# A mixer's attention heads: a packed rank-one correction in fixed PSUM banks becomes four small matmuls in rotating banks, and one weight unit moves

## Chip, core and metric

One core of one Trainium2 chip runs the whole program in one launch. The time is the device time of that core in microseconds; several executions are taken of each kernel and the median is given. One execution is also taken with the hardware profiler, which gives the trace.

## The reference, cut to what matters

Two decoder layers (model width 1024, 256 positions) and then one block with 16 experts. The part at hand is the forgetting attention (8 heads of 64) inside the parallel mixer of each of the two layers:

```
log_f = log_sigmoid(f_logit + b_f)
c = cumsum(log_f, axis=1).transpose(0, 2, 1)
logits = einsum('bhqd,bhkd->bhqk', qb, k) * scale + cb[..., None] - c[:, :, None, :]
p = softmax(where(key_pos <= q_pos, logits, -inf), axis=-1)
out = einsum('bhqk,bhkd->bhqd', p, v)
```

`cb` is c at the query's position: a number that is the same for all keys of one query row, so it leaves the softmax as it is. The mixer also holds a gated linear recurrence (lx, ly) and a retention with 4 heads (rq, rk, rv, rg); `w_out` joins the three. After it come cross attention to a memory (projections `w_ck`, `w_cv` of the memory, which depend on nothing in the layer) and a gated feed-forward.

## The kernel before, in words

**Weights in units.** The dense weights come in units of 1 MB: SP's queue loads one into W, ScalarE writes its high half as fp32r into WH (`high`, L953), VectorE the rest into WL (`low`, L1430), and TensorE multiplies in three passes (`mm3`: high x high, high x low, low x high). A projection unit is 48 matmuls of 256 columns, a `w_out` unit 24 of 512. ScalarE and VectorE work two units ahead (`unit`, `ahead`). Every engine runs its own program in order; semaphores join them.

**Order in a mixer (`mixer(l)` in each engine's program).** Projections lx, ly, q0, kk0, vv0; then `heads(i)` alternates with units: heads(0), q1, heads(1), kk1, heads(2), vv1, heads(3), rq, heads(4), rk, heads(5), rv, heads(6), rg, heads(7), first fill unit, heads(8), transposes tq and tk, second fill unit, heads(9), two retention scores (rs), w_out unit 1, retention products, w_out unit 2, w_out unit 0, the remaining fill units, w_out unit 3. `heads(i)` is three things on TensorE: `scores(i)`, `turned(i-1)` (three transposes of the probabilities, pt) and `values(i-2)` (O, two heads in one bank). VectorE takes the maxima of head i, then makes the low half of a unit, then the probabilities, and in every second head the low part of O in MXl (L1742), which frees O's bank. ScalarE makes a high half, then the exponentials (L1143), then copies pt out (L1150) and O's high part (L1156); behind that it copies out the projection (L1117 for kk, L1120 for vv). Generators (`beside`) put other work between: the forget chain, the recurrence, and in layer 0 the norm of the memory.

**Forget chain.** VectorE and ScalarE compute c for 8 heads in ZF (8 x 256). ScalarE writes the high part of -c to rows 0 to 7 of CN, a 72 x 256 tile in MXh, VectorE writes the low part to rows 64 to 71 (`forget`); rows 8 to 63 were set to zero. `scores(h)` adds -c to the logits with one matmul for each half of the queries: the stationary side is a column of ONE (a one in rows h and 64 + h, broadcast to 128 columns), the moving side is CN.

**PSUM banks.** Eight banks of 512 columns. PS 0 to 3 hold the output rows of w_out and of the other output projections; in the mixer, while they are free, scores(h) uses PS h mod 2 and turned(h) uses PS 2 + h mod 2, and each waits for the reader of two heads ago. PS 4 to 7 are a pool (`Banks`): `take` gives the next bank in turn, skipping those that a projection or an O holds, and TensorE waits until the earlier user of that bank has been read out (`freed`).

**Fill units.** `FILL` says which projections of the memory (k: w_ck, v: w_cv) stand where. `("post_mix", 0)` is the place behind layer 0's mixer, where TensorE otherwise waits for the two norms.

Of the kernel before, what the change touches and what calls it, by code (L numbers as in the profile page):

```python
# [136 lines left out]
class Units:  # L137
# [8 lines left out]
    def add(self, *unit):  # L146
# [6 lines left out]

FILL = {("mix", 0): (("k", 0), ("k", 1), ("k", 2), ("k", 3)), ("post_mix", 0): (("v", 0), ("v", 1), ("v", 2), ("v", 3)),
        ("post_cross", 0): (("k", 0), ("k", 1)), ("post_ffn", 0): (("k", 2), ("k", 3)),
        ("mix", 1): (("v", 0), ("v", 1), ("v", 2)), ("post_mix", 1): (("v", 3),), ("post_cross", 1): (), ("post_ffn", 1): ()}

# [40 lines left out]
def memory(nc, ctx):  # L200
# [66 lines left out]
    M.QR, M.KR, M.S1 = view(8192, 2, 256), view(8704, 2, 256), view(9216, 2, 256)  # L267
    M.R1, M.R2 = (v.rearrange("p (t h f) -> p t h f", t=2, h=4) for v in (M.DG, M.D2))
    M.ZF = [v[0:8, :] for v in (M.DG, M.D2, M.D3, M.JK[:, 0:256])]

    M.CN = M.MX[0][0:72, 6, :]

    M.ANG = M.S[:, 9216:9280].rearrange("p (t f) -> p t f", t=2)
    M.TURNS = M.S[:, 9280:9344].rearrange("p (t f) -> p t f", t=2)
# [30 lines left out]
def tensor_program(e, C):  # L305
# [147 lines left out]
    def mixer(l):  # L453
# [41 lines left out]

        def scores(h):
            c, po = h // 2, 64 * (h % 2)
            ps = PS[:, h % 2, :]
            if h >= 2:
                e.wait_ge(*at("sc_out", l, h - 2))  # L500
            elif l:
                e.wait_ge(*at("yfree", "ffn", l - 1, 0, h))
            if h % 4 == 0:
                e.wait_ge(*free("q", l, h // 4))
                e.wait_ge(*free("kk", l, h // 4))
            if h == 0:
                e.wait_ge(*at("forget", l))
                e.wait_ge(*at("one_hot"))
            one = M.ONE[0:72, h:h + 1].broadcast_to([72, 128])
            for t in range(2):  # L510
                o, nk = ps[:, 0:128] if t == 0 else ps[:, 128:384], 128 * (t + 1)
                mm(o, M.QT[po:po + 64, c, 128 * t:128 * t + 128], M.KT[po:po + 64, c, 0:nk], True, False)
                ins = mm(o, one, M.CN[:, 0:nk], False, True)
            ins.then_inc(*up("scores", l, h))

        def turned(h):
            P = M.PP[(12 * l + h) % 3]
            ps = PS[:, 2 + h % 2, :]
            if h >= 2:
                e.wait_ge(*at("pt_out", l, h - 2))  # L520
            elif l:
                e.wait_ge(*at("yfree", "ffn", l - 1, 1, h))
            e.wait_ge(*at("probs", l, h))
            for j in range(3):
                ins = e.transpose(ps[:, 128 * j:128 * j + 128], P[:, 128 * j:128 * j + 128], M.ID)
            ins.then_inc(*up("pt", l, h))

        def values(h):
            c, po, Q = h // 2, 64 * (h % 2), M.PQ[h % 2]
            ps = PS[:, 4 + C.banks.held[("o", l, c)], :] if h % 2 else take(("o", l, c), hold=True)  # L530
            e.wait_ge(*at("pt_out", l, h))
            if h % 4 == 0:
                e.wait_ge(*free("vv", l, h // 4))
            mm(ps[po:po + 64, 0:256], M.V[:, 0, 64 * h:64 * h + 64], Q[:, 0:256], True, False)
            mm(ps[po:po + 64, 128:256], M.V[:, 1, 64 * h:64 * h + 64], Q[:, 256:384], False, True).then_inc(*up("pv", l, h))
            if h % 2:
                drop(("o", l, c))
# [52 lines left out]
        if l == 0:  # L590
            beside.finish(memory)
            e.wait_ge(*free("turn", ("mem",), 6))
        f0, f1, *late = FILL[("mix", l)]
        fill(l, *f0)
        heads(8)
        e.wait_ge(*at("rot", l, 1, 1))
# [6 lines left out]
        ret_s(1)  # L603
        y = ("mix", l)
        e.wait_ge(*free("o", l, 1))
        for h in range(6, 8):
            e.wait_ge(*at("sc_out", l, h))
            e.wait_ge(*at("pt_out", l, h))
        out_unit("w_out", l, 1, y, start=True)
        beside.finish(rec)  # L610
        psY = two(take(("ry", l), hold=True))
        ret_v(0)
# [9 lines left out]
        beside.add(last)  # L622
        e.wait_ge(*at("lru", l))
        out_unit("w_out", l, 0, y)
        for u in late:
            fill(l, *u)
# [309 lines left out]
def scalar_program(e, C):  # L936
# [124 lines left out]
    def mixer(l):  # L1061
        ZF = M.ZF

        def forget():
            e.wait_ge(*at("wf", l))
            e.activation(M.FH, M.WF[:, :, :], ACT.Copy).then_inc(*up("forget_high", l))
            yield
            e.wait_ge(*free("fz", l))
            e.activation(ZF[1], ZF[0], ACT.Abs).then_inc(*step("act_step"))
            e.wait_ge(*now("act_step"))  # L1070
            e.activation(ZF[1], ZF[1], ACT.Exp, scale=-1.0).then_inc(*up("f_exp", l))
            yield
# [5 lines left out]
            e.wait_ge(*at("f_zero", l))  # L1078
            e.activation(M.CN[0:8, :], ZF[0], ACT.Copy, scale=-1.0).then_inc(*up("f_high", l))
            yield  # L1080

        def recurrence():
# [61 lines left out]
            ins.then_inc(*up("exp", l, h))  # L1144

        def turned(h):
            e.wait_ge(*at("pt", l, h))
            if h >= 2:
                e.wait_ge(*at("pv", l, h - 2))
            e.activation(M.PQ[h % 2][:, 0:384], PS[:, 2 + h % 2, 0:384], ACT.Copy).then_inc(*up("pt_out", l, h))  # L1150

        def values(h):
            if h % 2:
# [35 lines left out]
        f0, f1, *late = FILL[("mix", l)]  # L1189
        if l == 0:  # L1190
            beside.finish(memory)
        unit(heads, 7)
# [7 lines left out]
        last = retained()  # L1200
        beside.add(last)
        next(last)
        for u in late[:-1]:
            unit()
            fill_out(l, *u)
        unit()
        beside.finish(last)
        fill_out(l, *late[-1])
        unit()

    def cross(l):
# [190 lines left out]
def vector_program(e, C):  # L1402
# [216 lines left out]
    def mixer(l):  # L1619
        ZF = M.ZF  # L1620

        def forget():
            e.wait_ge(*at("forget_high", l))
            e.tensor_tensor(M.FL, M.WF[:, :, :], M.FH.bitcast(F32), ALU.subtract).then_inc(*up("forget_split", l))
            yield
            if l == 0:
                e.wait_ge(*at("cst"))
            else:
                e.wait_ge(*at("y", "ffn", 0))
# [12 lines left out]
            own()  # L1642
            e.tensor_tensor(ZF[3], ZF[3], ZF[2], ALU.add).then_inc(*step())
            own()
            stt(ZF[2], ZF[0], 0.0, ZF[3], ALU.min, ALU.subtract).then_inc(*step())
            yield
            own()
            e.tensor_tensor_scan(ZF[0], ZF[2], K["zero"][0:8, :].broadcast_to([8, 256]), 0.0, ALU.add, ALU.add).then_inc(*up("f_sum", l))
            e.wait_ge(*at("f_high", l))
            stt(M.CN[64:72, :], ZF[0], -1.0, M.CN[0:8, :].bitcast(F32), ALU.mult, ALU.subtract).then_inc(*up("forget", l))  # L1650
            yield

        def recurrence():
            e.wait_ge(*free("lx", l))
# [59 lines left out]

        def maxima(h):
            P, col = M.PP[(12 * l + h) % 3], 2 * h
            ps = PS[:, h % 2, :]
            e.wait_ge(*at("scores", l, h))
            if h >= 3:
                e.wait_ge(*at("pt", l, h - 3))  # L1720
# [3 lines left out]
            ins.then_inc(*up("sc_out", l, h))  # L1724
            e.wait_ge(*at("sc_out", l, h))
# [31 lines left out]
        def decayed(h):  # L1757
            P = M.PP[(12 * l + 8 + h) % 3]
            ps = full("rs", l, h)
            if h < 3:  # L1760
                e.wait_ge(*at("pt", l, h + 5))
# [51 lines left out]
        unit()  # L1813
        next(last)
        beside.add(last)
        for _ in FILL[("mix", l)][2:]:
            unit()
        beside.finish(last)
        unit()

# [575 lines left out]
```

## Time and profile before

| | |
|---|---|
| median of 3 runs | 2439.56 us (2438.62 to 2446.27) |
| profiled execution, its own time | 2446.27 us |
| its span, first to last instruction | 2444.5 us |
| mean granted TensorE clock | 0.861 |
| TensorE busy | 1869.2 us, 76% |
| VectorE busy | 813.5 us, 33% |
| ScalarE busy | 519.2 us, 21% |

The span leaves out 1.8 us around the instructions. In the profile an engine's row gives start, duration, engine, source line, operation, destination <- source tiles and a count; square brackets tell how long the engine sat idle before it and what ended that. PE is TensorE, PEld its weight loads, DVE VectorE, ACT ScalarE, SP SyncE. In tile names N, S and C are three large allocations that hold many tiles (C the constants, probabilities and their transposes; S queries, keys and values). The matmul helper is one line, L325, so matmuls are told apart by their tiles.

### The profile page before, as it was taken

What the parts mean: (1) busy time and instruction counts of PE and PEld (TensorE: products, weight loads), DVE (VectorE), ACT (ScalarE), POOL (GpSimd) and SP (SyncE); (2) the same over time, 40 slices, a digit from 0 to 9 for tenths busy, and PEclk for the clock granted to TensorE, in tenths of its full rate; (3) what the DMA queues carried; (4) which work ended last, traced back from release to release, by engine and by line L of the source; (5) the groups of instructions that cost most, each with busy time, mean ns of one, the idle gap of its engine ahead of it and who ended that gap; (6) DMA issues with size and microseconds to landing.
All of it is one profiled execution on the core that took longest, in us unless ns stands there. A gap on an engine that the chain in (4) does not pass through costs nothing.

```text
span 2444.5 us, 28941 instructions
## 1 busy us (share of the span) xinstructions
PE 1869.2 (76%) x12708; PEld 1217.9 (50%) x12708; DVE 813.5 (33%) x1269; ACT 519.2 (21%) x776; POOL 87.7 (4%) x140
## 2 busy tenths in 40 slices
PE   7989999999998999787766666666566666666665
PEld 7879899988787998776321111211121211122111
DVE  5645567766455667554100110011001100110012
ACT  5625433345344343332000000000000000000000
POOL 1200000011000000010000000000000000000000
PEclk9999999999999999867977876888788877887886
DMA  7334557663345677324999999999999999999996
GB/s 242 96 127 150 179 175 258 207 193 121 121 138 164 207 249 240 122 112 198 390 429 429 429 429 428 429 429 429 429 429 430 429 429 429 428 429 428 430 429 265
DMA packets 171068, 739.79 MB, mean 303 GB/s; under 512 B 6672, under 2 KB 133136, under 8 KB 146240
## 3 DMA queue, kind: packets, MB, share of 16 engines
q1 hardware_dynamic: 168592, 731.27, 75.2%
q0 software_dynamic: 2352, 6.69, 0.8%
q8 instruction: 100, 1.64, 0.3%
q14 instruction: 24, 0.20, 0.0%
HBM read 736.88 MB, written 1.05 MB: 302 GB/s over the span
## 4 chain that ended last, share of the span: by engine, by line
DMA 47%; PE 40%; DVE 7%; ACT 4%; issue 2%; POOL 0%; SPq 0%; DVEq 0%; ACTq 0%
PE PS L325 39%; DMA WB<-in_w_down 24%; DMA WB<-in_w_up 23%; DVE WL L1430 2%; ACT WH L953 2%; DMA W<-in_w_in 1%; DVE X L1425 1%; DVE C L1425 1%; DVE S L1425 1%; DVE C L1422 0%; DMA W<-in_w_ck 0%; DVE S L1497 0%; DVE T L1422 0%; ACT S L983 0%; ACT C L1318 0%
## 5 line engine op out<-in xcount | busy, mean ns | idle before, releaser
L325 PE MATMUL PS<-WB,XS 128*32 128x352 f32 x3072 | 365.2, 637 | 210.1 <-DMA WB<-in_w_up 122.6
L325 PE MATMUL PS<-WB,S 128*32 128x512 f32 x1408 | 269.6, 762 | 152.1 <-issue 77.7
L1430 DVE TENSOR_TENSOR WL<-W,WH 128x2048 fp32r<-128x2048 f32 x141 | 323.4, 2294 | 169.0 <-ACT WH L953 169.0
L325 PEld LDWEIGHTS PS<-WB,XS 128*32 128x32 f32 x3072 | 115.9, 141 | 456.8 <-issue 178.9
L1425 DVE SCALAR_TENSOR_TENSOR S<-S,PS 128x352 f32<-128x352 f32 (+1 forms) x110 | 63.3, 588 | 792.9 <-ACT S L1395 756.2
L325 PE MATMUL PS<-HTh,WH 128*128 128x256 f32 x1064 | 307.0, 289 | 8.4 <-DVE WL L1430 4.7
L953 ACT ACTIVATE WH<-W 128x2048 fp32r<-128x2048 f32 x141 | 269.0, 1908 | 205.0 <-PE PS L325 190.6
L325 PE MATMUL PS<-HTl,WH 128*128 128x256 f32 x1064 | 302.4, 284 | 0.0
L325 PE MATMUL PS<-HTh,WL 128*128 128x256 f32 x1064 | 302.2, 284 | 0.0
L325 PEld LDWEIGHTS PS<-WB,S 128*32 128x32 f32 x1408 | 71.7, 128 | 339.7 <-issue 224.7
L325 PEld LDWEIGHTS PS<-HTh,WH 128*128 128x128 f32 x1064 | 205.0, 193 | 10.6 <-DVE WL L1430 5.2
L325 PEld LDWEIGHTS PS<-HTl,WH 128*128 128x128 f32 x1064 | 205.2, 193 | 0.9
L325 PEld LDWEIGHTS PS<-HTh,WL 128*128 128x128 f32 x1064 | 205.2, 193 | 0.0
L1390 ACT ACTIVATE S<-PS 128x256 f32<-128x256 f32 x16 | 6.1, 384 | 852.8 <-PE PS L866 852.8
L325 PE MATMUL PS<-C,XS 128*32 128x352 f32 x1024 | 112.0, 593 | 69.4 <-DMA C<-in_w_up 37.9
L2112 DVE TENSOR_TENSOR N<-N,PS 128x512 f32<-128x512 f32 x60 | 41.3, 688 | 364.8 <-PE PS L325 364.8
L325 PE MATMUL PS<-WH,MXh 128*128 128x512 f32 x336 | 136.0, 405 | 2.0 <-issue 2.0
L325 PE MATMUL PS<-S 128*128 128x512 f32 (+3 forms) x288 | 105.6, 508 | 36.8 <-DVE S L2099 22.1
L325 PE MATMUL PS<-WL,MXh 128*128 128x512 f32 x336 | 133.3, 397 | 0.0
L325 PE MATMUL PS<-WH,MXl 128*128 128x512 f32 x336 | 133.1, 396 | 0.0
L325 PEld LDWEIGHTS PS<-C,XS 128*32 128x32 f32 x1024 | 36.7, 133 | 143.0 <-DMA C<-in_w_up 52.3
L325 PE MATMUL PS<-WH,HTh 128*128 128x256 f32 (+1 forms) x272 | 83.2, 306 | 15.9 <-DVE MXl L1742 7.8
(261 smaller groups left out, 2114.2 us busy)
## 6 DMA issues: line engine op xcount, KB each, us to landing
WB<-in_w_down SPq DMA_DIRECT2D x64, 2816.0 KB, 36.1
WB<-in_w_gate SPq DMA_DIRECT2D x48, 2816.0 KB, 35.9
WB<-in_w_up SPq DMA_DIRECT2D x48, 2816.0 KB, 35.9
C<-in_w_gate SPq DMA_DIRECT2D x16, 2816.0 KB, 36.5
C<-in_w_up SPq DMA_DIRECT2D x16, 2816.0 KB, 37.6
W<-in_w_in SPq DMA_DIRECT2D x31, 1024.0 KB, 6.7
S<-in_w_ada SPq DMA_DIRECT2D x24, 1024.0 KB, 5.3
W<-in_w_gate SPq DMA_DIRECT2D x22, 1024.0 KB, 7.9
```

Source lines behind the costliest of these rows:

```text
L325: return e.matmul(o, l, r, start=start, stop=stop, skip_group_check=True)
L953: e.activation(M.WH[m % 2][:, :], M.W[:, 2048 * (m % NW):2048 * (m % NW) + 2048], ACT.Copy).then_inc(*up("high", m))
L1390: e.activation(M.SG[ex % 2], ps[:, 0:256], ACT.Copy).then_inc(*freed("sg", ex))
L1425: return e.scalar_tensor_tensor(out=o, in0=a, scalar=s, in1=b, op0=o1, op1=o2)
L1430: e.tensor_tensor(M.WL[i][:, :], M.W[:, 2048 * (m % NW):2048 * (m % NW) + 2048], M.WH[i][:, :].bitcast(F32), ALU.subtract).then_inc(*up("l ...
L2112: e.tensor_tensor(o, o, ps, ALU.add).then_inc(*done_)
```

## The change

- `scores`: CN is now 8 x 256, as a pair (high and low) in MXl; a second pair CC in MXh holds +c. For each half of the queries there are four correction matmuls in place of one, with 8 rows each: for high and low, CC (stationary) times ones (moving), which adds c of the query, and ones times CN, which subtracts c of the key.
- `scores` and `turned` take their banks from the pool, by `take`, `full`, `free` and `freed`, and no longer PS 0 to 3.
- The forget chain: no zero fill; ScalarE copies +c's high part to CC, VectorE subtracts for the low part, waits for itself, writes -CC twice into CN and copies the 8 x 8 identity into ONE (which was built once at the start before, 64 rows twice).
- `FILL`: in layer 0 the unit k3 goes from the mixer to the head of post_mix, which then has five units; the code of the mixer handles exactly three fill units. Layer 1's lists are as they were.
- w_out's first unit waits for the earlier readers of PS 0 to 3 itself (in layer 1), not for the last scores and transposes.

```diff
-FILL = {("mix", 0): (("k", 0), ("k", 1), ("k", 2), ("k", 3)), ("post_mix", 0): (("v", 0), ("v", 1), ("v", 2), ("v", 3)),
+FILL = {("mix", 0): (("k", 0), ("k", 1), ("k", 2)), ("post_mix", 0): (("k", 3), ("v", 0), ("v", 1), ("v", 2), ("v", 3)),
...
-    M.CN = M.MX[0][0:72, 6, :]
+    M.CC, M.CN = [M.MX[0][0:8, 6 + i, :] for i in range(2)], [M.MX[1][0:8, 6 + i, :] for i in range(2)]
...
         def scores(h):
-            ps = PS[:, h % 2, :]
-            if h >= 2:
-                e.wait_ge(*at("sc_out", l, h - 2))
-            elif l:
-                e.wait_ge(*at("yfree", "ffn", l - 1, 0, h))
+            ps = take(("sc", l, h))
...
-            one = M.ONE[0:72, h:h + 1].broadcast_to([72, 128])
+            one = M.ONE[0:8, h:h + 1]
             for t in range(2):
                 o, nk = ps[:, 0:128] if t == 0 else ps[:, 128:384], 128 * (t + 1)
                 mm(o, M.QT[po:po + 64, c, 128 * t:128 * t + 128], M.KT[po:po + 64, c, 0:nk], True, False)
-                ins = mm(o, one, M.CN[:, 0:nk], False, True)
-            ins.then_inc(*up("scores", l, h))
+                for i in range(2):
+                    mm(o, M.CC[i][:, 128 * t:128 * t + 128], one.broadcast_to([8, nk]), False, False)
+                    ins = mm(o, one.broadcast_to([8, 128]), M.CN[i][:, 0:nk], False, i == 1)
+            ins.then_inc(*up("full", "sc", l, h))
...
         def turned(h):
-            ps = PS[:, 2 + h % 2, :]
-            if h >= 2:
-                e.wait_ge(*at("pt_out", l, h - 2))
-            elif l:
-                e.wait_ge(*at("yfree", "ffn", l - 1, 1, h))
+            ps = take(("pt", l, h))
...
-        for h in range(6, 8):
-            e.wait_ge(*at("sc_out", l, h))
-            e.wait_ge(*at("pt_out", l, h))
-        out_unit("w_out", l, 1, y, start=True)
+        out_unit("w_out", l, 1, y, of=None if l == 0 else ("ffn", l - 1), start=True)
...
-            ts(M.CN[0:64, :], M.CST[0:64, C_DEC:C_DEC + 256], 0.0, None, ALU.mult).then_inc(*up("f_zero", l))
...
             e.wait_ge(*at("f_high", l))
-            stt(M.CN[64:72, :], ZF[0], -1.0, M.CN[0:8, :].bitcast(F32), ALU.mult, ALU.subtract).then_inc(*up("forget", l))
-            yield
+            e.tensor_tensor(M.CC[1], ZF[0], M.CC[0].bitcast(F32), ALU.subtract).then_inc(*step())
+            yield
+            own()
+            for i in range(2):
+                ts(M.CN[i], M.CC[i].bitcast(F32), -1.0, None, ALU.mult)
+            e.tensor_copy(M.ONE[0:8, :], M.ID[0:8, 0:8]).then_inc(*up("forget", l))
```

## Rows read from the trace of the kernel before

**Rows 1.** The page: shares of the chain that ended last, by engine.
```profile
DMA 47%; PE 40%; DVE 7%; ACT 4%; issue 2%; POOL 0%; SPq 0%; DVEq 0%; ACTq 0%
```

**Rows 2.** Stages: us; busy PE, PEld, DVE, ACT, POOL; clock; DMA share; GB/s.
```profile
50.00:150.00 100.00, 88.56 (x600) 77.96 (x599) 61.87 (x141) 51.85 (x96) 14.22 (x14) 0.94 0.34 108
...
1200.00:2444.00 1244.00, 786.75 (x5362) 239.12 (x5362) 115.93 (x167) 28.88 (x69) 9.32 (x30) 0.79 0.99 421
```

**Rows 3.** TensorE in order of time: instructions ahead of which it sat idle.
```profile
53.26 0.46 PE L325 MATMUL PS<-S 64*128 64x128 f32 x2 [2.45 <-DVE MXh L1425]
...
89.94 0.55 PE L325 MATMUL PS<-WH,HTh 128*128 128x256 f32 x1 [3.89 <-DVE MXl L1742]
...
177.97 1.06 PE L401 MATMUL PS<-C,S 128*128 128x128 f32 x4 [2.85 <-DVE S L1425]
...
201.35 0.39 PE L325 MATMUL PS<-WH,MEMh 128*128 128x256 f32 x1 [1.36 <-DVE WL L1430]
...
336.47 0.39 PE L325 MATMUL PS<-HTh,WH 128*128 128x256 f32 x1 [2.10 <-DVE WL L1430]
...
556.36 0.46 PE L325 MATMUL PS<-S 64*128 64x128 f32 x2 [0.93 <-DVE MXh L1425]
...
588.47 0.55 PE L325 MATMUL PS<-WH,HTh 128*128 128x256 f32 x1 [3.89 <-DVE MXl L1742]
```

**Rows 4.** Busy time and granted clock behind waits, columns as in rows 2.
```profile
89.90:96.10 6.20, 6.16 (x29) 6.19 (x30) 0.42 (x2) 1.15 (x2) 0.00 (x0) 0.50 0.54 169
...
178.00:181.40 3.40, 3.40 (x17) 3.40 (x18) 0.76 (x2) 0.66 (x2) 0.52 (x1) 0.51 0.88 300
336.40:343.00 6.60, 6.53 (x51) 6.42 (x52) 4.34 (x8) 0.55 (x2) 0.00 (x0) 1.00 1.09 361
```

**Rows 5.** TensorE, layer 0: end of unit q1, then scores of head 1.
```profile
61.74 0.28 PE L325 MATMUL PS<-HTl,WH 128*128 128x256 f32 x1
61.86 0.28 PE L325 MATMUL PS<-HTh,WL 128*128 128x256 f32 x1
...
62.49 0.33 PE L325 MATMUL PS<-MXh,ONE 72*128 72x128 f32 x1
62.74 0.70 PE L325 MATMUL PS<-S 64*128 64x256 f32 x2
63.37 0.38 PE L325 MATMUL PS<-MXh,ONE 72*128 72x256 f32 x1
63.59 0.49 PE L525 MATMUL PS<-C 128*128 128x128 f32 x3
```

**Rows 6.** Layer 0: TensorE begins heads(5); VectorE's freeing of O.
```profile
109.09 0.48 PE L325 MATMUL PS<-S 64*128 64x128 f32 x2
...
115.68 0.41 DVE L1742 TENSOR_TENSOR MXl<-PS,MXh 128x256 fp32r<-128x256 f32 x1
```

**Rows 7.** The same around heads(7).
```profile
126.43 0.48 PE L325 MATMUL PS<-S 64*128 64x128 f32 x2
...
131.83 0.41 DVE L1742 TENSOR_TENSOR MXl<-PS,MXh 128x256 fp32r<-128x256 f32 x1
```

**Rows 8.** Layer 0: TensorE begins k1; ScalarE copies pt7.
```profile
137.07 0.36 PE L325 MATMUL PS<-MEMh,WH 128*128 128x256 f32 x1
...
137.51 0.48 ACT L1150 ACTIVATE C<-PS 128x384 f32<-128x384 f32 x1
```

**Rows 9.** Layer 0: TensorE begins vv1 and heads(3); ScalarE's copies of kk1, vv1.
```profile
72.50 0.39 PE L325 MATMUL PS<-WH,HTh 128*128 128x256 f32 x1
...
75.36 0.57 ACT L1117 ACTIVATE S<-PS 128x512 f32<-128x512 f32 x1
...
83.25 0.49 PE L325 MATMUL PS<-S 64*128 64x128 f32 x2
...
84.09 0.60 ACT L1120 ACTIVATE S<-PS 128x512 f32<-128x512 f32 x1
```

**Rows 10.** VectorE, 42 to 56 us, grouped by form: count, total, mean ns.
```profile
L1422 DVE TENSOR_SCALAR C<-C 8x256 f32<-8x256 f32 x2 | 0.6, 277 | 0.2 <-ACT C L1074 0.2
```

More of the change, by code:

```diff
@@ L507, in scores @@
                 e.wait_ge(*at("forget", l))
-                e.wait_ge(*at("one_hot"))
-            one = M.ONE[0:72, h:h + 1].broadcast_to([72, 128])
+            one = M.ONE[0:8, h:h + 1]
             for t in range(2):
@@ L525, in turned @@
                 ins = e.transpose(ps[:, 128 * j:128 * j + 128], P[:, 128 * j:128 * j + 128], M.ID)
-            ins.then_inc(*up("pt", l, h))
+            ins.then_inc(*up("full", "pt", l, h))
         def values(h):
@@ L530, in values @@
             ps = PS[:, 4 + C.banks.held[("o", l, c)], :] if h % 2 else take(("o", l, c), hold=True)
-            e.wait_ge(*at("pt_out", l, h))
+            e.wait_ge(*free("pt", l, h))
             if h % 4 == 0:
@@ L592, in mixer @@
             e.wait_ge(*free("turn", ("mem",), 6))
-        f0, f1, *late = FILL[("mix", l)]
+        f0, f1, f2 = FILL[("mix", l)]
         fill(l, *f0)
@@ L605, in mixer @@
         e.wait_ge(*free("o", l, 1))
-        for h in range(6, 8):
-            e.wait_ge(*at("sc_out", l, h))
-            e.wait_ge(*at("pt_out", l, h))
-        out_unit("w_out", l, 1, y, start=True)
+        out_unit("w_out", l, 1, y, of=None if l == 0 else ("ffn", l - 1), start=True)
         beside.finish(rec)
@@ L624, in mixer @@
         out_unit("w_out", l, 0, y)
-        for u in late:
-            fill(l, *u)
+        fill(l, *f2)
         beside.finish(last)
@@ L1077, in forget @@
             e.wait_ge(*at("f_sum", l))
-            e.wait_ge(*at("f_zero", l))
-            e.activation(M.CN[0:8, :], ZF[0], ACT.Copy, scale=-1.0).then_inc(*up("f_high", l))
+            if l:
+                e.wait_ge(*at("y", "ffn", 0))
+            e.activation(M.CC[0], ZF[0], ACT.Copy).then_inc(*up("f_high", l))
             yield
@@ L1146, in turned @@
         def turned(h):
-            e.wait_ge(*at("pt", l, h))
+            ps = full("pt", l, h)
             if h >= 2:
                 e.wait_ge(*at("pv", l, h - 2))
-            e.activation(M.PQ[h % 2][:, 0:384], PS[:, 2 + h % 2, 0:384], ACT.Copy).then_inc(*up("pt_out", l, h))
+            e.activation(M.PQ[h % 2][:, 0:384], ps[:, 0:384], ACT.Copy).then_inc(*freed("pt", l, h))
         def values(h):
@@ L1188, in mixer @@
         e.activation(M.S1, ps, ACT.Tanh, scale=0.5).then_inc(*up("rg_tanh", l))
-        f0, f1, *late = FILL[("mix", l)]
+        f0, f1, f2 = FILL[("mix", l)]
         if l == 0:
@@ L1202, in mixer @@
         next(last)
-        for u in late[:-1]:
-            unit()
-            fill_out(l, *u)
         unit()
         beside.finish(last)
-        fill_out(l, *late[-1])
+        fill_out(l, *f2)
         unit()
@@ L1625, in forget @@
             yield
[L1626 to L1629, printed above, removed]
-            ts(M.CN[0:64, :], M.CST[0:64, C_DEC:C_DEC + 256], 0.0, None, ALU.mult).then_inc(*up("f_zero", l))
             ps = full("fz", l)
@@ L1716, in maxima @@
             P, col = M.PP[(12 * l + h) % 3], 2 * h
-            ps = PS[:, h % 2, :]
-            e.wait_ge(*at("scores", l, h))
+            ps = full("sc", l, h)
             if h >= 3:
-                e.wait_ge(*at("pt", l, h - 3))
+                e.wait_ge(*at("full", "pt", l, h - 3))
             for t, (a, b, m) in enumerate(((0, 128, C_MASK + 128), (128, 384, C_MASK))):
@@ L1723, in maxima @@
                                              K["mxx"][:, col + t:col + t + 1])
-            ins.then_inc(*up("sc_out", l, h))
-            e.wait_ge(*at("sc_out", l, h))
+            ins.then_inc(*freed("sc", l, h))
+            e.wait_ge(*free("sc", l, h))
             ts(K["nmx"][:, col:col + 2], K["mxx"][:, col:col + 2], -1.0, None, ALU.mult).then_inc(*up("nmx", l, h))
@@ L1760, in decayed @@
             if h < 3:
-                e.wait_ge(*at("pt", l, h + 5))
+                e.wait_ge(*at("full", "pt", l, h + 5))
             else:
@@ L1815, in mixer @@
         beside.add(last)
-        for _ in FILL[("mix", l)][2:]:
-            unit()
+        unit()
         beside.finish(last)
@@ L1883, in vector_program @@
     e.wait_ge(*at("id"))
-    for i in range(2):
-        ins = e.tensor_copy(M.ONE[64 * i:64 * i + 64, :], M.ID[0:64, 0:8])
-    ins.then_inc(*up("one_hot"))
     nrm = norming(("mix", 0), par("pre_mix0", 0, 8))
```

## The prediction, made before the change was run

> **What bounds the kernel now.** I read the chain of waits first. Its shares [rows 1] are mostly DMA and TensorE, and the table by stages says where each holds [rows 2]: from 1200 us on the DMA engines are busy 0.99 of the time (expert weights), TensorE works in their shadow, and nothing of the change lies there. The change lies in the two mixers, about 50 to 200 us and 550 to 690 us. In 50 to 150 us TensorE is busy 88.56 of 100 us and DMA 0.34, so there TensorE's order of work sets the pace, and what is lost is lost to the end: the expert stream starts when the dense part lets go of its buffers.
>
> Then I listed TensorE's waits over 0.5 us in the mixers [rows 3]. A wait ahead of rs0 stays as it is; three of each mixer matter: ahead of the first head (2.45 and 0.93 us, on the forget chain), 3.89 us ahead of rq (both layers), and 2.85 us ahead of the retention transposes. Last I looked at the granted clock behind them [rows 4]: behind the 3.89 us wait it is 0.50 for 6.2 us, behind 2.85 us it is 0.51 for 3.4 us, behind a wait of 2.10 us it stays 1.00. Half of a stretch at 0.50 is lost: for rq 89.94 to 96.1 us costs 3.1 us more, and 3.0 in layer 1. So the rq wait costs 7 us per layer, and it is about a bank: rq takes the bank of the first O pair, which VectorE frees in MXl (L1742), after the low half of a weight unit.
>
> **Matmuls.** Per head 2 correction matmuls go and 8 come, each with 128 or 256 columns: 6 more, three of each width. The trace has two of them [rows 5]: start to next start 0.25 us (128 columns, 62.49 to 62.74) and 0.22 us (256 columns, 63.37 to 63.59), but each has an f32 instruction behind it whose weight load is exposed. In a run of equal fp32r matmuls 256 columns take 0.12 us (61.74 to 61.86). The new ones stand in groups of four of one kind, so I take 0.12 us for each, 0.71 us per head; the bounds are 0.54 (128 columns at half of 0.12) and 1.4 (all at 0.22 to 0.25). The Trainium skill ("TensorE: Matmul & The Clock Gate", section "LDWEIGHTS (loading the stationary operand)") has a weight load go by columns and not by rows, so 8 rows in place of 72 save nothing; its P / 1.2 makes an estimate of 107 ns per 128-column load, 0.64 us per head, and the sum 0.8 us lower. Nothing hides these columns but a wait that TensorE has anyway: heads 5 and 7, below. So 12 heads x 0.71 = +8.5.
>
> **Banks.** Before, scores and transposes sit in banks PS 0 to 3 and the pool of four serves the rest. After, each takes from the pool. I followed every take in issue order through both versions. Layer 0 after, pool banks 0 to 3: sc0 2, q1 3, sc1 0, pt0 1, kk1 2, sc2 3, pt1 0, o0 1, vv1 2, gates 3, memory transposes 0, sc3 2, pt2 3, rq 0, memory 1 and 2, sc4 3, pt3 0, o1 1, rk 2, sc5 3, pt4 0, rv 1, sc6 2, pt5 3, o2 0, rg 1, sc7 2, pt6 3, k0 0, pt7 1, o3 2, tq 3, tk 0, k1 1, rs0 2. Layer 1 is turned otherwise but has the same neighbours from sc3 on. What follows:
>
> - rq no longer takes O's bank. Its waits go, 2 x 3.89 = -7.8, and the slow clock behind them, -6.1. In layer 0 the third memory transposes take o0's bank half a unit later, and I count +0.3 there.
> - rv takes o1's bank right behind heads(5). O is freed when DVE's MXl at 115.68 ends, 116.1; rk ended at 109.1 [rows 6], so 7.0 us after it (an ACT table load is in this chain). TensorE's own head lasts 2.8 us (83.25 to 86.05, the start of the rq wait [rows 3, 9]). rv now starts 4.2 us later, in layer 1 the same: +8.4. The visible wait is 3.5 us, since the six new matmuls fall into it.
> - k0 (layer 1: v0) takes o2's bank right behind heads(7): 126.43 to 132.24 is 5.8 us [rows 7], 3.0 us over the head: +6.0, seen as 2.3 us of wait.
> - k1 (v1) takes pt7's bank. ACT copies that at 137.51 + 0.48, behind the high half of a weight unit; TensorE starts k1 at 137.07 [rows 8]: 0.9 us, +1.8.
> - sc3 takes vv1's bank the moment vv1 is done. ACT frees it at 84.69; scores began at 83.25 [rows 9]: 1.44 us, +2.9 for both layers.
> - Layer 0 only: vv1 takes kk1's bank, and ACT copies kk1 out late, at 75.36 to 75.93, behind the squares of the memory norm [rows 9]. That chain starts from head 0 and moves by 1.4 us (forget chain 0.7, its matmuls 0.7), to 77.3. TensorE began this unit at 72.5 [rows 9] and now comes 2.8 us later (forget chain and three heads), at 75.3, so it waits 2.0 us. Half of it replaces waiting for VectorE later in the same unit: +1.0.
>
> The waits that the old code had at w_out (sc_out, pt_out of heads 6 and 7) stood for work long done: 0.
>
> **Clock behind the new waits.** 3.5 us lies between 2.85 (1.7 us lost) and 3.89 (3.1): I take 2.5 twice. 2.3 us lies between 2.10 (nothing) and 2.85: 1.0 twice. Together +7.0, from 0 to 12.
>
> **Forget chain.** The zero fill of 64 rows goes (hidden in VectorE's slack), the split becomes a tensor_tensor of like cost, and behind it come a wait for itself, two 8x256 tensor_scalar at 0.28 us [rows 10] and a copy of 8x8, about 0.7 us. TensorE waits for it in both layers [rows 3]: +1.4, from 1.0 to 2 (3.7 if the clock falls for longer in layer 0; there the ACT and VectorE chain would hide it). The one-hot copy at the start is off the path: 0.
>
> **k3 moved.** Out of the mixer of layer 0 it leaves w_out's last unit behind k2 alone, the order that layer 1 already has, where no wait is listed there. In post_mix it is a fifth unit where four cover the norm; the only wait there is 1.36 us for a WL at 201.35 [rows 3], which stays behind whichever unit is second. Same matmuls, same loads on SP's queue in another order: 0, from -1.4 to +2.
>
> **Sum.** 8.5 - 7.8 - 6.1 + 0.3 + 8.4 + 6.0 + 1.8 + 2.9 + 1.0 + 7.0 + 1.4 = +23.4 us. The profiled execution took 2446.3 us (span 2444.5), so 2469.7 for its like; it was the longest of three, 6.7 us over the median. From the median of 2439.6 I forecast 2463.
>
> **Rivals.**
>
> *No slower, or faster.* One mechanism: the rotation takes away the rq wait, -13.9 with its clock, and VectorE frees O soon enough for rv and k0. For it: TensorE arrives at each head 0.7 us later, which shortens every wait for VectorE. Against it: 7.0 and 5.8 us after the unit's end are not reached by a head of 3.5. If the new waits all vanish, 16 x 0.71 + 1.4 + 0.3 - 13.9 = -0.8: 2439. It is faster by more than 0.3% only if the matmuls moreover cost under 0.3 us a head, near 2432.
>
> *Waits cancel.* New waits cost just what the rq waits gave back; matmuls and forget chain remain: 16 x 0.71 + 1.4 = +12.8, 2452. For it: both are the same chain behind O.
>
> *Worse: the clock does not recover.* There are nine new waits (five in layer 0, four in layer 1) of 0.9 to 3.5 us, and a unit between two of them lasts under 6 us. If each costs 3 us of clock, as rq's did, that is 27 us where I count 7: +43, 2483. For it: 0.50 for 6.2 us after 3.89. Against it: 1.00 behind 2.10 [rows 4]; most of the nine are shorter than that. The Trainium skill ("TensorE: Matmul & The Clock Gate", section "A second HAM failure mode: psum-queue depth-cycling") says that small idles between groups of matmuls, where the banks are cycled, make the clock swing between its levels; by that rule this case is what comes.
>
> *The change does not do what it says:* k3's move turns out to fill the 2.85 us wait. It can't: that wait stands in the middle of k2, ahead of k3's place.
>
> **How the numbers follow.** Main case 0.61, waits cancel 0.16, worse 0.12, no slower 0.11 (of it faster 0.03, below 2432.2); k3 has no case of its own. 0.3% is 7 us, about what a measurement of this kernel can tell from no change. The main case's own range is 2454 to 2474 (new clock losses 0 to 12, matmuls 0.54 to 1.0). For 8 in 10 the range takes in the cancelling case and goes half of the way to the worse one: 2449 to 2478. Slower than 2446.9: 0.89, same 0.08.
>
> **What would show it.** Right: no wait at rq in either layer; a wait of about 3.5 us ahead of rv and 2.3 ahead of k0 (v0) behind MXl L1742; about 1.4 us ahead of sc3 behind ACT; correction matmuls 0.12 us apart; from 1200 us on the same durations, shifted. Wrong: if those takes don't wait; if correction matmuls are over 0.2 us apart; if out_unit 3 or the post_mix units of layer 0 wait over 1.5 us; if the clock is 0.5 through whole units.

## The result, and the profile after

| | before | after |
|---|---|---|
| median | 2439.83 us (2438.62 to 2446.27, 4 runs) | 2478.21 us (2477.39 to 2480.56, 4 runs) |
| profiled execution, its own time | 2446.27 us | 2478.76 us |
| its span | 2444.5 us | 2477.0 us |
| mean granted TensorE clock | 0.861 | 0.857 |

The ratio is 1.0153, with an interval of 1.014 to 1.0167: the change costs 38.4 us. The forecast was 2463.0 us with a range of 2449 to 2478. So the sign was right, the loss was 15 us larger than forecast, and the time lies on the upper end of the range: this median is 0.2 us above 2478, the median of all 29 executions of the changed kernel is 2478.4 us (2472.6 to 2484.1), and the ratio applied to the 2439.6 us that the forecast started from gives 2476.9.

The chain's shares (the answer to [rows 1]) and the stages ([rows 2]) look as they did: from 1225 us on the DMA engines set the pace, in the mixers TensorE does. In the second fence the columns are those of [rows 2]; its first row has TensorE busier than before, 89.48 us of 100 and not 88.56, but at a granted clock of 0.83 and not 0.94.

```profile
DMA 46%; PE 41%; DVE 7%; ACT 3%; issue 2%; POOL 0%; SPq 0%; DVEq 0%; ACTq 0%
```

```profile
50.00:150.00 100.00, 89.48 (x547) 78.20 (x547) 55.15 (x136) 46.84 (x90) 14.34 (x14) 0.83 0.30 95
...
1225.00:2470.00 1245.00, 797.74 (x5406) 241.50 (x5406) 113.23 (x161) 28.94 (x69) 8.42 (x29) 0.79 0.99 423
```

TensorE's waits in the changed kernel, in order of time, answer to [rows 3]: start, duration, instruction, idle time before it and what ended it.

```profile
53.90 0.76 PE L324 MATMUL PS<-S 64*128 64x128 f32 x2 [3.08 <-DVE ONE L1636]
...
90.87 0.48 PE L324 MATMUL PS<-S 64*128 64x128 f32 x2 [1.42 <-ACT S L1109]
...
120.48 0.55 PE L324 MATMUL PS<-WH,HTh 128*128 128x256 f32 x1 [3.75 <-DVE MXl L1726]
...
145.93 0.55 PE L324 MATMUL PS<-MEMh,WH 128*128 128x256 f32 x1 [2.27 <-DVE MXl L1726]
156.19 0.35 PE L324 MATMUL PS<-MEMh,WH 128*128 128x256 f32 x1 [0.81 <-ACT C L1139]
167.31 1.66 PE L324 MATMUL PS<-S 64*128 64x256 f32 x8 [4.35 <-DVE MXl L1726]
196.84 1.11 PE L400 MATMUL PS<-C,S 128*128 128x128 f32 x4 [2.85 <-DVE S L1411]
...
637.98 0.55 PE L324 MATMUL PS<-WH,HTh 128*128 128x256 f32 x1 [3.28 <-DVE MXl L1726]
662.51 0.55 PE L324 MATMUL PS<-WH,MEMh 128*128 128x256 f32 x1 [2.95 <-DVE MXl L1726]
```

The 3.89 us ahead of rq are gone in both layers. In their place stand, in layer 0, 1.42 us ahead of sc3, 3.75 ahead of rv, 2.27 ahead of k0 and 0.81 ahead of k1; in layer 1 they are 1.42, 3.28, 2.95 and 0.81. That is 16.7 us of new waits, with the very releasers that the walk through the banks had named. The retention transposes come at 196.84 us and not at 177.97 [rows 3], 18.9 us later; in layer 1 they come at 713.38 and not at 673.74, 39.6 us later. So all of the loss is made by then. The two profiled spans differ by 32.5 us only, because the profiled execution of before was 6.4 us over its median.

The scores of head 1, the answer to [rows 5]:

```profile
66.35 0.49 PE L324 MATMUL PS<-S 64*128 64x128 f32 x2
66.76 0.32 PE L324 MATMUL PS<-ONE,MXh 8*128 8x128 f32 x1
66.92 0.27 PE L324 MATMUL PS<-MXl,ONE 8*128 8x128 f32 x1
67.04 0.27 PE L324 MATMUL PS<-ONE,MXh 8*128 8x128 f32 x1
67.15 0.27 PE L324 MATMUL PS<-MXl,ONE 8*128 8x128 f32 x1
67.35 0.70 PE L324 MATMUL PS<-S 64*128 64x256 f32 x2
67.98 0.37 PE L324 MATMUL PS<-ONE,MXh 8*128 8x256 f32 x1
68.19 0.28 PE L324 MATMUL PS<-MXl,ONE 8*128 8x256 f32 x1
...
68.93 0.36 PE L324 MATMUL PS<-HTh,WH 128*128 128x256 f32 x1
```

Read the starts, not the durations: the 8-row matmuls are 0.11 to 0.21 us apart. From the first score matmul to the unit behind the head it is 2.58 us here and was 1.77 us before (62.07 to 63.84): 0.81 us more per head.

Now the two mixers as a whole, from the first head to the retention transposes, first of before, then of after. The columns are again stretch, length, busy time by engine, clock, DMA.

```profile
53.30:178.00 124.70, 112.87 (x721) 98.52 (x721) 71.51 (x150) 57.05 (x98) 15.88 (x15) 0.93 0.34 110
556.40:673.70 117.30, 106.26 (x688) 92.70 (x688) 63.46 (x118) 50.33 (x80) 14.89 (x13) 0.94 0.36 117
```

```profile
53.90:196.80 142.90, 127.50 (x768) 110.93 (x768) 70.52 (x149) 56.90 (x98) 16.00 (x15) 0.86 0.29 95
577.70:713.40 135.70, 120.02 (x737) 104.33 (x737) 62.20 (x118) 50.03 (x80) 14.97 (x13) 0.89 0.31 101
```

Together they grew from 242.0 to 278.6 us, by 36.6. Length less TensorE's busy time is its idle time: 22.9 us before, 31.1 after, so 8.2 of the 36.6 are waiting. The new matmuls are 16 x 0.81 = 13.0. What is left, 15.4 us, is TensorE doing the same work at a lower clock, and the clock column (ahead of the DMA share) says so: 0.86 and 0.89 where it was 0.93 and 0.94. The forecast had put the clock at +0.9 net. These are sums from one profiled execution each. Where two of them run the same instructions in the mixers, TensorE's busy time differs by 1.5 us (219.1 here, 217.6 in e3_fill) and 2.1 us (247.5 here, 245.4 in e9_after), and figures for the clock are no finer than that.

Four windows of layer 0 show where it is lost. They are a stretch from the end of heads(2) into vv1, then heads(6), the unit behind it, and the end of heads(7) with the wait of 2.27 us.

```profile
77.20:80.60 3.40, 3.40 (x12) 2.35 (x13) 1.57 (x9) 3.40 (x8) 1.11 (x2) 0.51 0.24 79
...
128.40:131.80 3.40, 3.40 (x20) 2.40 (x19) 0.98 (x6) 2.53 (x3) 0.00 (x0) 1.00 0.00 0
131.80:135.20 3.40, 3.40 (x17) 3.21 (x16) 3.25 (x5) 1.31 (x6) 0.00 (x0) 0.51 0.12 20
142.10:145.90 3.80, 1.56 (x5) 0.75 (x5) 3.61 (x8) 1.63 (x6) 0.00 (x0) 0.50 0.00 1
```

The first and third have TensorE busy for all of their 3.40 us, no wait over 0.15 us stands between rv (120.48) and k0 (145.93), and still the clock is 0.51. What came just before is a head: heads(6) at full clock, with no wait in it, and then the unit at 0.51. At 142.10 the clock is already low while TensorE still has the end of heads(7) to do, ahead of the wait. In the kernel before, each low stretch of the mixers (one with the clock at 0.50) began in a wait of 2.45 us or more or within 2.1 us behind one (for those of rq and the retention transposes see [rows 3, 4]). The prediction had no term for a low clock with no wait ahead of it, and the experiments go after it.

### The profile page after: what moved, and what is told of

Same layout as the page of the kernel before. It is cut to its first block, busy times and chain, and to the rows that moved or that the text cites. A ratio compares the mean times of both kernels' runs of the same rounds, so it can differ in the third digit from the quotient of the medians.

```text
span 2477.0 us, 29133 instructions
## 1 busy us (share of the span) xinstructions
PE 1895.8 (77%) x12804; PEld 1237.2 (50%) x12804; DVE 811.8 (33%) x1271; ACT 519.7 (21%) x776; POOL 87.6 (4%) x140
## 4 chain that ended last, share of the span: by engine, by line
DMA 46%; PE 41%; DVE 7%; ACT 3%; issue 2%; POOL 0%; SPq 0%; DVEq 0%; ACTq 0%
PE PS L324 40%; DMA WB<-in_w_down 23%; DMA WB<-in_w_up 22%; DVE WL L1416 2%; ACT WH L941 2%; DMA W<-in_w_in 1%; DVE X L1411 1%; DVE C L1411 1%; DVE C L1408 0%; DMA W<-in_w_ck 0%; DVE S L1411 0%; DVE S L1483 0%; DVE T L1408 0%; ACT C L1304 0%; PE PS L517 0%
## 5 line engine op out<-in xcount | busy, mean ns | idle before, releaser
L324 PE MATMUL PS<-WB,S 128*32 128x512 f32 x1408 | 275.5, 768 | 152.7 <-issue 77.8
## 6 DMA issues: line engine op xcount, KB each, us to landing
C<-in_w_up SPq DMA_DIRECT2D x16, 2816.0 KB, 36.6
```

The source lines that it names most:

```text
L324: return e.matmul(o, l, r, start=start, stop=stop, skip_group_check=True)
```

## The experiments

Two theories stood against each other. W: the added loss is the clock behind the new waits, priced too low. N (narrow): matmuls that use 8 rows lower the clock by themselves, waits or none. The first expectations also have S: so many waits close together keep the clock down, also where none stands just ahead. Each run is compared with runs of the kernel before on the same chip.

### Each part alone

**e1_rotate**: before, with only the banks of scores and transposes taken from the pool.

```diff
-            ps = PS[:, h % 2, :]
+            ps = take(("sc", l, h))
...
-            ps = PS[:, 2 + h % 2, :]
+            ps = take(("pt", l, h))
```

> The kernel before with only the banks changed: scores and transposes take theirs from the pool; the packed correction, the forget chain and the fill units stay as before. Theory W (the clock falls only behind waits, as the prediction has it): waits ahead of rv, k0 (v0), k1 (v1), sc3 as in the changed kernel, each 0 to 0.8 us longer since no new matmuls fall into them, no wait at rq; waits and clock together +10 to +14 us over the kernel before. Theory N (the four 8-row corrections per half of a head pull the clock down as well, without a wait): the same here, +10 to +14, and the slow stretches that the changed kernel has with no wait ahead of them (77 us, 132 us) are absent. Theory S (so many waits close together keep the clock down): those slow stretches are here too, +18 to +24 us.

Measured 2465.67 us, ratio 1.0105 (1.0091 to 1.0119): +25.8. Its waits in layer 0, and its two mixers:

```profile
76.34 0.55 PE L325 MATMUL PS<-WH,HTh 128*128 128x256 f32 x1 [3.58 <-ACT S L1106]
89.36 0.49 PE L325 MATMUL PS<-S 64*128 64x128 f32 x2 [1.42 <-ACT S L1109]
117.15 0.55 PE L325 MATMUL PS<-WH,HTh 128*128 128x256 f32 x1 [4.30 <-DVE MXl L1730]
139.85 0.55 PE L325 MATMUL PS<-MEMh,WH 128*128 128x256 f32 x1 [3.16 <-DVE MXl L1730]
151.49 0.35 PE L325 MATMUL PS<-MEMh,WH 128*128 128x256 f32 x1 [0.81 <-ACT C L1139]
```

```profile
53.00:191.20 138.20, 117.47 (x721) 102.92 (x721) 71.56 (x150) 57.39 (x98) 15.82 (x15) 0.89 0.30 99
572.10:700.00 127.90, 111.02 (x688) 96.41 (x688) 63.27 (x118) 50.46 (x80) 14.83 (x13) 0.91 0.32 107
```

The instructions are those of the kernel before (x721, x688), so busy time compares directly: 228.5 us against 219.1. That is 9.4 us of lower clock, and idle time grew by 14.7 us (37.6 against 22.9). Eleven low stretches begin in the two mixers up to the retention transposes of layer 1, where the kernel before has seven, and each begins in a wait or within 2.1 us behind one; that at 91.4 us behind a wait of only 1.42 us (0.50 for 3.4 us). The waits themselves are longer than in the changed kernel (3.16 against 2.27 us, 3.58 against none): without the six additional matmuls per head TensorE comes earlier to the same buffers. So waits alone cost clock, and more of it than the prediction's 7.0 less 6.1. The +25.8 us are more than any of the three theories gave (10 to 14 for W and N, 18 to 24 for S), but the slow stretches with no wait ahead of them, which S expected here, are absent.

**e2_narrow**: before, with only the 8-row corrections and their forget chain; banks fixed.

```diff
-                ins = mm(o, one, M.CN[:, 0:nk], False, True)
+                for i in range(2):
+                    mm(o, M.CC[i][:, 128 * t:128 * t + 128], one.broadcast_to([8, nk]), False, False)
+                    ins = mm(o, one.broadcast_to([8, 128]), M.CN[i][:, 0:nk], False, i == 1)
```

> The kernel before with only the corrections changed: eight matmuls of 8 rows per head in place of two of 72, and the longer forget chain; fixed banks and fill units as before. Measured in the changed kernel: 0.81 us more per head, forget chain 0.6 and 0.5 us; of the 16 heads two are ahead of the rq wait, which shortens. Theory W: 14 x 0.81 + 1.1 = +12.4 us, and some 3 us if the clock falls longer at head 0. Theory N: over that 8 to 14 us of slow clock in stretches that have no wait ahead of them, +20 to +26 us. Theory S: as W.

Measured 2461.37 us, ratio 1.0088 (1.0075 to 1.0102): +21.5. The rq wait shrank to 3.07 us, no new one came, and the mixers are:

```profile
54.90:190.80 135.90, 125.66 (x768) 109.07 (x768) 70.60 (x149) 56.90 (x98) 16.02 (x15) 0.88 0.30 100
571.90:697.10 125.20, 114.88 (x736) 99.97 (x736) 62.30 (x118) 50.05 (x80) 14.99 (x13) 0.93 0.33 109
```

19.1 us longer than before, with 2.3 us less idle time and 13.0 us of matmuls: 8.4 us of clock where no wait was added. The clock is 0.50 from 78.3, 119.2 and 139.7 us with no wait ahead of any. N's 20 to 26 us hold; W and S had 12 to 15.

**e3_fill**: before, with only k3 moved.

```diff
-FILL = {("mix", 0): (("k", 0), ("k", 1), ("k", 2), ("k", 3)), ("post_mix", 0): (("v", 0), ("v", 1), ("v", 2), ("v", 3)),
+FILL = {("mix", 0): (("k", 0), ("k", 1), ("k", 2)), ("post_mix", 0): (("k", 3), ("v", 0), ("v", 1), ("v", 2), ("v", 3)),
```

> The kernel before with only the fill unit k3 moved to the place behind layer 0's mixer. All theories: 0 us, within 2 us; TensorE waits in layer 0 as before (2.85 us inside k2, 1.36 us at the second unit behind the mixer). A rival that explains part of the surplus: +3 us or more here, with a wait at w_out's last unit.

Measured 2441.14 us over 11 executions, ratio 1.0001 (0.9992 to 1.001): nothing, as forecast.

The three alone sum to 47 us and the whole change costs 38, so the parts overlap. In the mixers e1_rotate and e2_narrow add 43.2 us together and the whole change 36.6: 4.2 us less of idle time, as matmuls fall inside waits that TensorE has anyway, and 2.4 us less of busy time. That the latter is two causes meeting in one low stretch is likely, but not shown.

### Is it the waits or the rows?

**e4_wide**: the changed kernel with the same four corrections per half, but their operands padded with zero rows from 8 to 128.

```diff
-                    mm(o, M.CC[i][:, 128 * t:128 * t + 128], one.broadcast_to([8, nk]), False, False)
+                    mm(o, M.CC[i][:, 128 * t:128 * t + 128], one.broadcast_to([128, nk]), False, False)
```

> The changed kernel with the same corrections padded to 128 rows: rows 8 to 127 of both operands are zero, filled ahead by VectorE off the path. Same number of matmuls, same columns, same banks. Theories W and S: the same time as the changed kernel, within 2 us, and the same slow stretches. Theory N, if it is the number of rows that counts: the slow stretches without a wait vanish, 6 to 12 us faster than the changed kernel. Theory N, if zeros count as little as absent rows: the same as the changed kernel.

Measured 2473.22 us, ratio 1.0137 (1.0123 to 1.0151): 5.0 us faster than the changed kernel in its first runs (1.0153, an interval that overlaps) and 8.7 us faster than in e9_after (1.0169, one that doesn't). In the mixers TensorE's busy time falls from 247.5 to 233.8 us with the same matmuls, and its idle time rises from 31.1 to 34.7: it comes earlier to the waits (1.80 us ahead of vv1, 3.10 ahead of k0), which give a quarter of the gain back. Each low stretch that is left begins in a wait or within 1.5 us behind one, as N by rows had it. W and S had the time within 2 us of the changed kernel, and the same slow stretches. As the size isn't settled by this, the next kernels take the waits away first.

**e9_after**: the changed kernel once more, beside the runs that follow.

> The changed kernel once more, beside the others: about 2478 us, ratio 1.015.

Measured 2481.88 us, ratio 1.0169 (1.0155 to 1.0183). Its mixers have clocks of 0.88 and 0.89, and low stretches with no wait ahead of them begin at 65.1 and 75.3 us in layer 0; in the first profiled execution they began at 77.2 and 131.8. Where they fall varies; both executions have some.

**e5_nowait**: the changed kernel, but three takes pass over the bank that is freed last. `take` goes one bank on where the next in turn is the one named.

```diff
-        while i in self.held.values():
+        while i in self.held.values() or i == shun:
...
+        proj_r("w_in", l, 10, HT, ("rv", l), off=8, avoid=("o", l, 1))
...
+        fill(l, *f0, avoid=("o", l, 2))
...
+        fill(l, *f1, avoid=("pt", l, 7))
```

> The changed kernel, but rv and the first fill unit pass over the bank of the O pair just finished, and the second fill unit passes over the bank of the last transposes; each takes the next one in turn. The waits behind O and pt7 go: 3.75, 2.27, 0.81 us in layer 0 and 3.28, 2.95, 0.81 in layer 1, 13.9 together. Theory W (the clock falls only behind waits): with them their slow clock, 14 + 6 to 8 = 20 to 22 us faster than the changed kernel, about 2457. Theory N (the 8-row corrections pull the clock down without a wait too): part of the slow stretches stays, without waits ahead of them; 12 to 17 us faster, 2461 to 2466.

Measured 2446.56 us, ratio 1.0029 (1.0018 to 1.0041): 35 us faster than e9_after. That is more than the 12 to 22 us expected, so the total decides nothing between W and N. One reason wasn't foreseen: the rotation behind these takes is another one too, and the 4.35 us ahead of the retention scores went in both layers. Waits left are 1.42 us ahead of sc3 and 0.50 us ahead of k1 in each layer. The mixers, then heads(5) and what is behind it:

```profile
53.60:178.00 124.40, 119.63 (x769) 104.20 (x769) 70.37 (x149) 56.74 (x98) 16.00 (x15) 0.93 0.34 109
559.20:680.00 120.80, 116.03 (x737) 100.47 (x737) 62.10 (x118) 49.97 (x80) 15.00 (x13) 0.93 0.34 113
...
110.10:113.30 3.20, 3.20 (x18) 2.24 (x18) 0.81 (x6) 3.10 (x3) 2.29 (x4) 1.00 0.24 99
113.30:116.70 3.40, 3.40 (x16) 3.04 (x15) 3.36 (x5) 2.21 (x7) 3.32 (x3) 0.50 0.00 0
123.50:126.90 3.40, 3.40 (x13) 2.35 (x13) 3.33 (x9) 1.42 (x6) 0.00 (x0) 0.50 0.00 0
```

Against the changed kernel idle time is 21.5 us less and busy time 11.9 us less (235.7 against 247.5): the clock that came with the waits. But it is still 0.50 behind heads at which TensorE never stopped, from 75.7, 113.3 and 123.5 us, and from 615.0 and 635.5 us. So a part of it has no wait to hang on.

**e11_nowait_wide**: e5_nowait with operands padded to 128 rows, as in e4_wide. Between this kernel and e5_nowait only the rows differ (and a zero fill by VectorE, off the path).

```diff
-            one = M.ONE[0:8, h:h + 1]
+            one = M.ONE[:, h:h + 1]
```

> The changed kernel without the waits behind O and the last transposes (2446.6 us with 8 rows) and with the corrections padded with zeros to 128 rows. Theory N by rows: the stretches of slow clock that have no wait ahead of them (76, 113, 124, 615, 636 us) vanish, 5 to 9 us faster than the 8-row twin, 2438 to 2442. If rows matter only beside waits: the same as the twin.

Measured 2436.71 us, ratio 0.9981 (0.997 to 0.9991): 9.9 us faster than e5_nowait (each set against 2440.3 and 2440.2 us of before), faster even than the kernel before (by 0.2%), with the same matmuls in the same order and 2.2 us more idle time (a wait of 2.25 us ahead of vv1 in layer 0). That is a little faster than N by rows had it (2438 to 2442).

```profile
53.40:176.00 122.60, 115.57 (x769) 101.48 (x769) 70.40 (x150) 56.94 (x98) 16.07 (x15) 0.96 0.34 111
557.30:672.50 115.20, 110.43 (x737) 96.59 (x737) 62.11 (x118) 50.01 (x80) 15.03 (x13) 0.97 0.35 118
...
107.00:130.00 23.00, 23.00 (x172) 20.69 (x171) 14.95 (x29) 11.45 (x19) 10.22 (x9) 1.00 0.38 128
```

The last row spans the same heads(5), its unit and heads(6): 1.00 throughout. Busy time is 226.0 us against 235.7. The low stretches without a wait ahead are gone; those left begin within 2.1 us behind one.

**e7_fixed_wide**: the same test on e2_narrow (banks fixed), with the edit of e4_wide.

> The kernel before with the eight corrections per head and the longer forget chain, in fixed banks, and padded with zeros to 128 rows; beside its 8-row twin, which took 2461.4 us (+21.5). Theory W: as the twin, within 2 us. Theory N by rows: only columns and forget chain stay, 14 x 0.81 + 1.1 = +12.4, and up to 3 us of clock at head 0: 2452 to 2456.

Measured 2450.68 us, ratio 1.0045 (1.0031 to 1.0058): +10.4 where the 8-row twin had +21.5.

```profile
53.50:181.00 127.50, 116.94 (x768) 102.78 (x768) 70.50 (x150) 56.69 (x98) 16.11 (x15) 0.95 0.33 106
562.20:684.30 122.10, 111.69 (x737) 98.12 (x737) 62.31 (x118) 49.97 (x80) 15.03 (x13) 0.96 0.34 111
```

Idle time is the same within 0.4 us (21.0 and 20.6), busy time 228.6 against 240.5 us. Each low stretch again begins in a wait or within 1.5 us behind one. Not all of the 11.9 us is clock, though. Here are the last correction of heads(1) and the transposes behind it, at full clock, first of e2_narrow (8 rows), then of this kernel (128).

```profile
69.41 0.28 PE L324 MATMUL PS<-MXl,ONE 8*128 8x256 f32 x1
69.62 0.55 PE L525 MATMUL PS<-C 128*128 128x128 f32 x3
```

```profile
65.07 0.29 PE L324 MATMUL PS<-MXl,ONE 128*128 128x256 f32 x1
65.19 0.49 PE L525 MATMUL PS<-C 128*128 128x128 f32 x3
```

The transposes stand 0.21 us behind the 8-row matmul and 0.12 us behind the 128-row one. From its first score matmul to the next unit this head takes 2.58 us with 8 rows and 2.45 with 128. Over 16 heads that is 2.1 us at full clock; the other 9.8 us of busy time are the lower clock, and of the 9.7 us between e5_nowait and e11_nowait_wide 7.6 are.

Twice, then, with the waits behind the banks and without them, 8 rows in place of 128 cost 10 to 11 us, of which 8 to 10 are clock. N stands, and so does W: both were right about a part.

**e8_half**: e2_narrow without the two matmuls per half that add c of the query.

```diff
-                    mm(o, M.CC[i][:, 128 * t:128 * t + 128], one.broadcast_to([8, nk]), False, False)
```

> The kernel before in fixed banks with four 8-row corrections per head in place of eight: those that add the query's own c are left out, which leaves the softmax as it is. Two more matmuls than before per head. Theory W: 14 x 0.27 + 1.1 = +4.9 us and up to 3 at head 0: 2445 to 2448. Theory N: the clock loss shrinks with the 8-row columns from about 9 to about 4 us: 2448 to 2451.

Measured 2445.39 us, ratio 1.0022 (1.001 to 1.0034): +5.1, what W expected and not N. That is 16 us less than e2_narrow for half of the 8-row matmuls. A head is 0.45 us shorter than there (2.13 us for heads(1)), 7.2 us for 16; the rest is the clock. Against the kernel before no loss of clock is left: busy time in the mixers is 223.5 us, 4.4 more than there, and the longer heads alone account for that. So the loss of clock doesn't grow in proportion to the number of 8-row matmuls. Where it sets in wasn't tried, nor whether it is the number that counts: the two that were left out are also the two with CC on the stationary side and ONE broadcast on the moving side.

### A faster kernel

**e10_rq**: before, with rq's take passing over the first O pair's bank.

```diff
+        proj_r("w_in", l, 8, HT, ("rq", l), off=8, avoid=("o", l, 0))
```

> The kernel before with one choice of bank changed: rq passes over the bank of the first O pair and takes the next in turn. It prices the rq wait with its clock. The prediction's figures: 2 x 3.89 us of wait and 6.1 us of slow clock, -13.9 us in all, about 2426. If a wait costs only itself: -7.8. If the later banks shift so that a new wait comes: less.

Measured 2429.28 us, ratio 0.9951 (0.9938 to 0.9964): -11.0 us. In its profiled execution (2424.37 us, the fastest of six) the two mixers are 14.0 us shorter than in the profiled execution of the kernel before (its slowest of four): 8.3 us of idle time, of which the two waits are 7.8, and 5.6 us of busy time, the clock behind them. That is near what the prediction counted; the medians differ by 11.0.

**e6_best**: the same, and the first two retention scores pass over the bank of the last O pair.

```diff
+            ps = take(("rs", l, h), avoid=("o", l, 3) if h < 2 else None)
```

> The kernel before with rq passing over the first O pair's bank and the first two retention scores passing over the last O pair's bank. The 3.89 and 4.35 us waits of both layers go: 16.5 us, and of slow clock 6.1 us at rq and up to 5 at the retention scores: 2412 to 2420.

Measured 2414.07 us, ratio 0.9889 (0.9873 to 0.9905): -26.2 us against the kernel before and 64 us less than the changed kernel. The waits of over 0.8 us that are left in the mixers are the known ones ahead of the first head and of the retention transposes, here one of each:

```profile
163.90 1.11 PE L402 MATMUL PS<-C,S 128*128 128x128 f32 x4 [2.85 <-DVE S L1426]
...
544.98 0.46 PE L326 MATMUL PS<-S 64*128 64x128 f32 x2 [0.93 <-DVE MXh L1426]
```

```profile
52.70:163.90 111.20, 107.40 (x720) 93.64 (x720) 71.45 (x150) 57.02 (x98) 15.87 (x15) 0.98 0.37 123
545.00:649.40 104.40, 101.55 (x689) 88.65 (x689) 63.42 (x118) 50.36 (x80) 14.92 (x13) 1.00 0.40 131
```

Against the kernel before the mixers are 26.4 us shorter: 16.2 us of idle time (two waits of 3.89 and two of 4.35 are 16.5), and 10.2 us of busy time, at a clock of 0.98 and 1.00.

## Why the prediction came out as it did, point by point

- **What bounds the kernel.** Right. The loss is made in the mixers and carried to the end; from 1225 us on nothing changed but the start.
- **Matmuls, 0.71 us per head.** Measured 0.81, 1.2 us more over the 12 heads that were counted. The step from one to the next is 0.11 to 0.21 us: 0.11 to 0.12 inside a group, near the 107 ns that the prediction gives as the estimate for a weight load, and 0.16 or 0.21 behind the first of each group of four. The prediction took the 0.22 us behind the old 72-row correction for the exposed weight load of the f32 instruction that follows; but those same transposes stand only 0.12 us behind a 128-row correction, so the rows of the correction have a part in it.
- **The rq waits.** Right: gone in both layers. Their clock, put at 6.1 us, came back as 5.6 us in the mixers of e10_rq, though not all of it at the median.
- **rv, +4.2 us later per layer and 3.5 us of wait.** Measured 3.75 and 3.28 us of wait. From heads(5) to rv the delay against before grew by 4.6 us in layer 0 (from 4.02 to 8.66).
- **k0 and v0, 2.3 us.** Measured 2.27 and 2.95.
- **k1 and v1, 0.9 us.** Measured 0.81 twice.
- **sc3, 1.44 us.** Measured 1.42 twice.
- **vv1 in layer 0, a wait of 2.0 us worth +1.0.** It didn't show: no wait over 0.15 us stands there; TensorE, at 0.50 for 10.2 us from 53.3 and at 0.51 from 77.2 us, had lost that time already. Padded (e4_wide) it comes back as 1.80 us, and with rotation alone it is 3.58.
- **Forget chain, 0.7 us each.** Measured 0.63 in layer 0 (3.08 against 2.45) and 0.48 in layer 1 (1.41 against 0.93). Behind it in layer 0 the clock is 0.50 for 10.2 us in the first profiled execution and for 3.4 us in e9_after; with the old chain it is 3.4 us in the kernel before and 6.8 us in e3_fill. So it isn't shown that the longer chain costs clock there, which the prediction priced at 3.7 in place of 1.4 and set aside.
- **k3 moved, 0.** Right (e3_fill).
- **The clock, -6.1 + 7.0 = +0.9 us.** This is the step that was mis-sized: about +15.4 us, and the difference of 14.5 is nearly all of the 15.2 us by which the forecast fell short. The other terms sum to +22.5 in the forecast and to 23.0 as measured (38.4 less 15.4). It failed in two ways. First, it priced each new wait by itself, from single waits in a kernel that otherwise ran at full clock, took those of 2.0 us and less as free, since a wait of 2.10 us had been [rows 3, 4], and so put 1.0 us on those of 2.3. In the kernels with more waits even 1.42 us was followed by a stretch at 0.50 (e1_rotate, 9.4 us of clock in all). Second, it had 8 rows in place of 72 change nothing. That nearly holds for the steps of the matmuls (8 rows in place of 128 cost 0.13 us a head), but the clock paid for it: 8 to 10 us against 128 rows, shown by e7_fixed_wide and e11_nowait_wide.
- **The range.** Its upper end was drawn by weighing the rivals and not from the terms: the new clock losses and matmuls at their stated bounds give 2471.5 and not the 2474 of the main case, and even its 12 us for the new waits had no room for a clock that falls with no wait. That 2478 was met to within the spread of the runs is luck.

Of the rivals, "the clock does not recover" (2483 us, 0.12) ended nearer to 2478 than the main case did, and for half of its reason: it had waits alone. The Trainium skill ("TensorE: Matmul & The Clock Gate", section "A second HAM failure mode: psum-queue depth-cycling") says that small idles between groups of matmuls in cycled banks make the clock swing. e1_rotate agrees: there the cycling alone took the low stretches of the two mixers from seven to eleven, though most of them stand at waits of 3 to 4 us. In the changed kernel several begin where TensorE had no idle.

**What stays open.** How the loss grows with the number of 8-row matmuls or with their kind (e8_half doesn't show any), and between 8 and 128 rows. How much of the changed kernel's 15.4 us belongs to each cause: the two alone gave 9.4 and 8.4, but they share stretches. And of the 2.5 us of delay that arise between the retention transposes of layer 0 (18.9) and the first head of layer 1 (21.4) the forget chain is 0.5; the rest was not followed up.

## What to carry to other kernels

Where PSUM banks come from a rotating pool, walk through the takes and ask of each whose bank it gets and when that is read out; a take that passes over the bank freed last is a small edit, and here two of them were worth 26 us. Price a wait of TensorE together with the clock behind it, and don't price a series of short waits by a single one that stood alone. Matmuls with few rows take nearly the same time as full ones and still can cost clock in the work behind them, so compare a split into several small ones with zero-padded ones before believing that they are cheap.

## What the runs showed of the hardware that was not expected

- Multiplying 120 rows of zeros made the kernel faster: 2450.68 against 2461.37 us (e7_fixed_wide, e2_narrow) and 2436.71 against 2446.56 us (e11_nowait_wide, e5_nowait). The same matmuls in the same order took 228.6 in place of 240.5 us of TensorE's busy time in the mixers, and 226.0 in place of 235.7; at full clock a head took 0.13 us less, 2.1 us for 16, and the rest is the clock.
- A stretch at half clock followed a head of full TensorE occupation (128.40 to 131.80 at 1.00, then 131.80 to 135.20 at 0.51), and one came behind a wait of only 1.42 us in e1_rotate, where 2.10 us in the kernel before had been free.
- Correction matmuls with 128 columns stand 0.11 to 0.16 us apart, 256-column ones in a full unit 0.12 us: half of the columns saved next to nothing.
- The f32 transposes stand 0.21 us behind an 8-row correction matmul and 0.12 us behind a 128-row one (e2_narrow, e7_fixed_wide), at the same clock.
